# Four moves in the order of work of a hybrid mixer and expert layer

## The edit

Four edits. The first weight of the u projection is loaded after the second tile of frames and ahead of the 15 small tensors, the second one right behind them, and then come frame tiles 3 and 4. In the first half's search, VectorE's first row maximum of loop 2 follows the write of the chosen rows. The ninth early U row is multiplied after the transposes of the chosen keys and gates, its gelu comes after their copies, and VectorE reads the first keys from PSUM itself. One group in 8 is direct in place of one in 4.

```diff
-direct = lambda g: g % 4 == 3
-widened_before = lambda g: g - g // 4
+DIRECT = 8
+direct = lambda g: g % DIRECT == DIRECT - 1
+widened_before = lambda g: g - g // DIRECT
...
-    order += [(("ahead", n), None) for n in range(AHEAD)]
-    order += [(("idx", a), None) for a in range(3)]
+    order += [(("ahead", n), None) for n in range(AHEAD - 1)]
+    order += [(("idx", a), None) for a in range(3)] + [(("ahead", AHEAD - 1), None)]
...
-            for i in range(1, TT + 1):
+            def load_x(i):
                 sp.dma_start(x_first[:, i - 1, :], x[(i - 1) * P:i * P, :]).then_inc(first_landed[i], 16)
+
+            load_x(1)
+            load_x(2)
+            load_weight(sp, 0, 0)
...
             for dst, src in small_loads:
                 sp.dma_start(dst, src).then_inc(loaded, 16)
-            for n in range(branch_from1 + NW1):
+            load_weight(sp, 0, 1)
+            load_x(3)
+            load_x(4)
+            for n in range(2, branch_from1 + NW1):
                 load_weight(sp, 0, n)
...
-            for n in range(AHEAD):
+            for n in range(AHEAD - 1):
                 project(("ahead", n), hnT, DC, FIRST[1], HALF)
...
                 mm.then_inc(full_sem(name), 1)
+            project(("ahead", AHEAD - 1), hnT, DC, FIRST[1], HALF)
...
-                    pe.wait_ge(oh2_direct, g // 4 + 1)
+                    pe.wait_ge(oh2_direct, g // DIRECT + 1)
...
-            for n in range(6, AHEAD):
+            for n in range(6, AHEAD - 1):
                 gelu_ahead(n)
-            ac.sem_inc(gelu_done, AHEAD)
             ac.activation(numbers, iota[:].unsqueeze(2).to_broadcast([P, P, 4]), ACT.Copy).then_inc(numbers_ready, 1)
-            evac(("idx", 0), first_key, (0, HALF))
             evac(("idx", 1), second_key, (0, HALF))
             evac(("idx", 2), gate_chosen, (0, HALF))
+            gelu_ahead(AHEAD - 1)
+            ac.sem_inc(gelu_done, AHEAD)
...
-                if hf == 0:
-                    find_max(*heads[1][0])
                 pick_here(PH - 1)
...
                     dve.scalar_tensor_tensor(out=idx, in0=flat_picks(0), scalar=float(NKEY), in1=flat_picks(1), op0=ALU.mult,
                                              op1=ALU.add).then_inc(idx_ready, 1)
+                    find_max(*heads[1][0])
...
+            name = ("idx", 0)
+            filled(dve, name)
+            first_key = pair(name)[:, 0:HALF]
+            chain(dve.tensor_scalar(key_round, first_key, -3.5, 0.125, ALU.add, ALU.mult))
+            chain(dve.tensor_scalar(key_round, key_round, ROUND, None, ALU.add))
+            chain(dve.tensor_scalar(key_high, key_round, -ROUND, None, ALU.add))
+            dve.scalar_tensor_tensor(out=key_low, in0=key_high, scalar=-float(LOW), in1=first_key, op0=ALU.mult,
+                                     op1=ALU.add).then_inc(free_sem(name), 1)
             for a in range(3):
                 drained(dve, ("idx", a))
-            chain(dve.tensor_scalar(key_round, first_key, -3.5, 0.125, ALU.add, ALU.mult))
-            chain(dve.tensor_scalar(key_round, key_round, ROUND, None, ALU.add))
-            chain(dve.tensor_scalar(key_round, key_round, -ROUND, None, ALU.add))
-            dve.tensor_copy(key_high, key_round)
-            chain(dve.scalar_tensor_tensor(out=key_low, in0=key_round, scalar=-float(LOW), in1=first_key, op0=ALU.mult,
-                                           op1=ALU.add))
```

More of the change, by code:

```diff
@@ L249, in hybrid_program @@
         wsel = chosen[:, 0, HALF:SEQ]
-        first_key = chosen[:, 1, 0:HALF]
         second_key = chosen[:, 1, HALF:HALF + HALF // 2].bitcast(BF16)
```

## What the kernel has to compute

```python
hn = rmsnorm(h)
q, k, v, f, u, gate = split(hn @ w_in)
att = forgetting_attention(q, k, v, log_sigmoid(f + b_forget))   # 8 heads x 64
y   = s5_scan(u, ...)                                            # 32 groups, 64 complex states each
h   = h + (g0 * (att @ w_att) + g1 * glu(gelu(y))) @ w_out
hn  = rmsnorm(h)
qry = (hn @ w_query)                      # 8 heads x 2 halves x 128
v1, i1 = top_k(qry0 . keys0, 16); v2, i2 = top_k(qry1 . keys1, 16)
best, pos = top_k(v1[:, None] + v2[None, :], 16)
idx  = e1 * 128 + e2                      # one of 16384 experts
w    = softmax(best) * gelu(expert_u[idx] . hn)
h    = h + sum(w * expert_v[idx])
out  = rmsnorm(h)[16:]
```

## Where the time went without the edit

| what | value |
| --- | --- |
| time, median of 3 runs | 1661.62 us (1661.1 to 1664.15) |
| the profiled execution: its own time, its span | 1663.18 us, 1661.1 us |
| TensorE matmul busy | 1575.1 us, 95% |
| VectorE busy | 1184.5 us, 71% |
| ScalarE busy | 314.5 us, 19% |
| GpSimd busy | 886.8 us, 53% |
| DMA | 489.56 MB, mean 295 GB/s |
| chain that ended last | DMA 36%, PE 31%, DVE 15%, POOL 10% |

### One profiled run, no edit

The page is one execution under the profiler, slowest core; times in us unless marked ns, Lnnn a source line. Parts: engine busy times, 40 slices in busy tenths (PEclk is TensorE's granted clock), DMA queues, the critical chain, the costliest instruction groups (busy, mean ns, idle before and its releaser), DMA issues.

```text
span 1661.1 us, 19663 instructions
## 1 busy us (share of the span) xinstructions
PE 1575.1 (95%) x6670; PEld 1124.5 (68%) x6670; DVE 1184.5 (71%) x2464; ACT 314.5 (19%) x704; POOL 886.8 (53%) x1117
## 2 busy tenths in 40 slices
PE   7989988999899899988999999999999999999997
PEld 6667764687678668877466666666666666666664
DVE  5778698488687769899566767666666666676665
ACT  4133420221344112277000000001000000000001
POOL 6857576268685557700544444546455444545441
PEclk9999999999999999999999999999999999999999
DMA  6422244384899885300999999999999999999996
GB/s 219 129 87 90 64 140 139 114 272 140 328 406 364 326 268 171 119 1 30 361 409 409 409 409 409 409 405 403 409 409 406 409 409 409 409 409 400 409 409 271
DMA packets 139154, 489.56 MB, mean 295 GB/s; under 512 B 16544, under 2 KB 17056, under 8 KB 138928
## 3 DMA queue, kind: packets, MB, share of 16 engines
q0 software_dynamic: 73728, 268.47, 41.2%
q1 hardware_dynamic: 65328, 219.85, 35.8%
HBM read 483.53 MB, written 4.72 MB: 294 GB/s over the span
## 4 chain that ended last, share of the span: by engine, by line
DMA 36%; PE 31%; DVE 15%; POOL 10%; issue 6%; ACT 1%; SPq 1%; DVEq 0%; POOLq 0%; ACTq 0%
DMA ring<-in_expert_v,chosen 20%; DMA ring<-in_expert_rows,chosen 16%; PE pair L774 12%; PE pair L1117 5%; PE pair L1107 4%; POOL ring L743 4%; DVE temp L1440 3%; DVE ring L1566 3%; DVE ring L1563 2%; PE pair L807 2%; PE pair L786 2%; PE pair L1064 1%; POOL temp L692 1%; PE pair L1136 1%; POOL gate_all L691 1%
## 5 line engine op out<-in xcount | busy, mean ns | idle before, releaser
L743 POOL DMA_INDIRECT ring<-in_expert_rows,chosen x256 | 297.0, 1160 | 315.0 <-DVE ring L1563 170.0
L1117 PE MATMUL pair<-temp,hnT 128*128 128x512 f32 x984 | 443.4, 594 | 10.5 <-DVE hnT L1440 10.1
L1566 DVE SCALAR_TENSOR_TENSOR ring<-ring,chosen 128x1024 f32<-128x1024 f32 x256 | 328.9, 1285 | 162.1 <-DMA ring<-in_expert_v,chosen 161.0
L1107 PE MATMUL pair<-hnT,temp 128*128 128x256 f32 x1904 | 430.4, 379 | 0.0
L1107 PEld LDWEIGHTS pair<-hnT,temp 128*128 128x128 f32 x1904 | 362.5, 190 | 99.2 <-issue 56.8
L1563 DVE SCALAR_TENSOR_TENSOR ring<-ring 128x1024 f32<-128x1024 f32 x256 | 310.9, 1224 | 138.9 <-DMA ring<-in_expert_rows,chosen 138.4
L743 POOL DMA_INDIRECT ring<-in_expert_v,chosen x256 | 256.1, 1000 | 270.4 <-DVE ring L1566 244.3
L1117 PEld LDWEIGHTS pair<-temp,hnT 128*128 128x128 f32 x984 | 185.7, 190 | 199.8 <-issue 194.1
L1414 ACT ACTIVATE hnT<-pair 128x256 f32<-128x256 f32 x119 | 45.6, 383 | 783.5 <-PE pair L1107 783.5
L774 PE MATMUL pair<-hnT,gate_all 128*128 128x256 f32 x576 | 128.8, 379 | 0.0
L774 PEld LDWEIGHTS pair<-hnT,gate_all 128*128 128x128 f32 x576 | 107.7, 191 | 13.3
(11 more groups left out here) (306 smaller groups left out, 1824.6 us busy)
## 6 DMA issues: line engine op xcount, KB each, us to landing
temp<-in_expert_v SPq DMA_DIRECT2D x126, 512.0 KB, 6.7
temp<-in_expert_u SPq DMA_DIRECT2D x119, 512.0 KB, 6.8
gate_all<-in_w_query SPq DMA_DIRECT2D x27, 512.0 KB, 4.1
ring<-in_w_g SPq DMA_DIRECT2D x16, 512.0 KB, 3.6
gate_all<-in_w_g SPq DMA_DIRECT2D x11, 512.0 KB, 6.6
gate_all<-in_expert_u SPq DMA_DIRECT2D x9, 512.0 KB, 3.6
ring<-in_w_u SPq DMA_DIRECT2D x8, 512.0 KB, 4.2
ring<-in_w_k SPq DMA_DIRECT2D x8, 512.0 KB, 4.2
```

The source lines that it names most:

```text
L743: pool.indirect_dma_start(out=gathered[:, g % SLOTS, :], out_offset=None, in_=(expert_rows, expert_v_rows)[part], in_offset=bass.IndirectO ...
L1107: mm = pe.matmul(u_out[n % 2], u_in[:, n % 2, c * P:(c + 1) * P], hnT[:, c, FIRST[1]:L], start=(c == 0), stop=(c == DC - 1))
L1117: mm = pe.matmul(pairs[i][:, b * 512:(b + 1) * 512], weighed[n][:, i * P:(i + 1) * P], rows_of_v[:, b * 512:(b + 1) * 512], start=False, s ...
L1566: dve.scalar_tensor_tensor(out=fin, in0=slot, scalar=wsel[:, at:at + 1], in1=fin, op0=ALU.mult, op1=ALU.add).then_inc(row_done, 1)
```

## Measured

The edit saved 0.61% of the run time.

The changed kernel takes 1653.8 us (median of 8 runs, 1652.06 to 1657.94); the kernel before, run beside it, 1663.97 us (8 runs, 1661.1 to 1667.08). The ratio is 0.9939, with a 95% interval from 0.9925 to 0.9953: 0.61% faster, some 10.2 us (7.8 to 12.5). The forecast was 1654.4 us from 1661.62, which is 7.2 us. The profiled execution took 1653.67 us with a span of 1651.8.

A forecast was written before the change was run, and what follows sets the result against it. It took TensorE as busy up to loop 1 and pacing much of loop 2, and VectorE as bounding the one-hot stage. Gains of 1.9, 1.5, 2.3 and 1.5 sum to 7.2 us, from 1661.62 to 1654.4 us, between 1649.5 and 1658.8.

The forecast's parts named there:

- the last stage: Final sweep: its bytes and order stay, so what its start gains should reach the end.
- The start: Wait of the u projection for its weight, 12.79 to 14.72 us: about 1.9 us go and should last.
- Loop 2: Chosen rows and gathers come some 5 us sooner, but TensorE paces much of it: 1.5 us, between 0.5 and 5.
- The keys: Chosen experts to first marks: marks could begin near 704 us, not 707.1, but ScalarE's first widening starts late: 2.3 us.
- The one-hot stage: Bound by VectorE: eight groups change direct one-hots for marks, 2.1 us; counted as 1.5 us.
- a loss to ScalarE: One-hot stage: eight more widenings, 5.4 us against 15.5 of waiting; some marks wait for ScalarE, so 1.5 us counted.
- The forecast's way to a slower kernel: One-hot stage: ScalarE becomes the pace, its 15.5 us waits stay; about 10 us added, near 1664 us; slower: 0.03.

## Looking back

### Why the forecast had the right direction and too small a size

The forecast was 7.2 us of gain as a sum of four terms; 10.2 us (7.8 to 12.5) were measured. All four edits act where the profile said, but by the traces of the two kernels every term was sized too small, and losses between them that the forecast had at nothing gave a part back. That the time of 1653.8 us came within 0.6 us of the forecast 1654.4 is in part luck: the kernel before, run beside the changed one, took 1663.97 us, 2.35 more than the 1661.62 from which the forecast was counted.

**Main cause.** Waits and work ahead of the last stage were cut in four places, and the last stage kept its length (878.46 us before, 878.62 after), so the sum arrived at the end. In the traces the four are worth 3.9 us at the start (the new order of loads), 2.9 in loop 2 (its first maximum behind the chosen rows), 2.8 between the chosen keys and the first marks (the ninth U row behind the transposes, with VectorE reading the first keys itself), and 2.6 in the one-hot stage (fewer direct groups); 2.9 us were lost in between. Taken back one at a time, the start's edit cost about 2.5 us by the times, loop 2's edit 3.1, the keys' edit 3.0, none of them clear of noise by itself; for the direct groups the times showed nothing, and the stage's own length says 1.8. So the sizes rest on the traces.

**The start was sized at 1.9 us, as a wait for a weight.** That wait was there, and 1.6 us of it went. But TensorE came out of it slow: its first 11 products took 0.43 us each before, 0.22 after. With the old order put back the granted clock over those products was 0.51, the lower of the two levels (1.2 of 2.4 GHz), after TensorE had stood idle for 4.5 us. With the old order kept and 30 products of zeros in the wait, the projection took 14.90 us instead of 17.20 and the kernel was 0.16% faster (0.04 to 0.28). So the wait cost its own length and a slow stretch behind it, and the step that failed is the one that counted idle time alone. The wait does not cause all of the slow stretch, though. In five kernels with the new order (the changed one, three with one other edit taken back, and one with the new order alone) the clock first rose at 11.18, 11.25, 11.64, 15.93 and 17.13 us, their projections took 14.91, 14.91, 14.90, 16.28 and 16.59 us, and loop 1 began at 84.2, 84.2, 84.2, 85.6 and 86.5 us, against 88.1 before. The 3.9 us are thus the better case, and the worst of the five gained 1.6 us, near the forecast. With the old order and the wait left empty the projection took 17.20 and 17.83 us, longer than in any of the five. The Trainium skill, page "TensorE: Matmul & The Clock Gate", section "Part 1: The HAM clock gate", says that the array starts at half its clock, that activity raises it, and that the moment differs from run to run. The traces agree, with the moments of the first rise given above.

**Loop 2 was sized at 1.5 us because TensorE was 80 to 90% busy.** It is not TensorE that paces its first part. VectorE, on whose row maxima the loop's steps depend, waited 22.0 us for gathered rows before and 18.2 after, and from 442 to 522 us the DMA runs at 390 to 410 GB/s in both kernels, so the time in which it idles ahead of the gathers is not made up later. The loop became 2.9 us shorter (100.96 to 98.04, and 100.92 with this edit alone taken back); over the eight kernels traced, four with the edit and four without, it is 2.3 us between the means. The 4.55 us for which VectorE had stood at the first maximum did not come through in full. In the last part the forecast's reading holds: from 482 to 502 us TensorE is busy for 19.59 us or more of 20 in both kernels.

**The keys were sized at 2.3 us.** The first marks came 2.78 us sooner. About 1.1 us of that are the transposes, which began 0.06 us after the gates instead of 1.18; the rest lies between them and the marks, where VectorE now reads the first keys itself. The forecast had taken something off because the late row's products and gelu now stand ahead of ScalarE's first widening, and marks have only two buffers. The gelu did stand there (702.60 to 702.98 us), but VectorE had two first one-hots to make in that time and was not held. What the forecast left out is that TensorE, with that row to do, is less idle as the stage begins: between the transposes and the stage's products it had waited 1.35 and 2.90 us before, and 0.68 after. Its clock over 700 to 720 us was 0.83 before and 1.00 after, which is worth about 0.6 us: with this edit alone taken back the stage took 73.54 us instead of 72.91, at a clock of 0.83 again. In all eight kernels traced the spell goes with this edit: the four that have it show none there, the four without it one of 3.4 or 6.8 us.

**The one-hot stage was sized at 1.5 us, 2.1 less a loss to ScalarE.** It became 2.6 us shorter, of which some 0.6 belong to the keys' edit, as above. With one group in 4 direct again the stage was 1.8 us longer (74.74 against 72.91), so this term came near its forecast. The loss to ScalarE was smaller than the 0.6 us taken off: VectorE waited 0.4 us for it, while ScalarE's own waits for marks fell from 15.5 to 7.9 us. The forecast's way to a slower kernel, ScalarE as the pace with its waits of 15.5 us unshrunk, failed here: those waits were slack. Its price of about 10 us was also not worked out; the eight added widenings of 0.673 us come to 5.4 us.

**What the forecast had at nothing.** Between the loops 1.9 us were lost. Near the second norm of the first half 0.86 us went in a load of frames, for which VectorE waited 3.62 us instead of 2.76 and TensorE behind it 1.89 instead of 1.03, and 0.96 in a spell of the lower clock that lasted 6.8 us instead of 3.4. Neither shows as the edits' doing: of the four other kernels with the new order two had a spell of 3.4 us there and two none, and only one had the longer wait. From loop 1's first product of inputs to loop 2's first logits the changed kernel took 329.56 us in this trace, the kernel before 327.69, and the six others 325.89 to 327.58: no other trace shows this loss. Another 0.9 us went in the second merge, where TensorE waited 2.99 us for a weight of the attention branch that it had waited 2.15 for: a lead over a load that does not move is given back there. Why the load did not come sooner with the rest was not tested.

### What to carry to other kernels

Price a wait of TensorE of some microseconds by the pace of the products behind it as well as by its own length: compare the time per product of one shape before and after it. Where a loop's later part runs with a full DMA, look for the idle DMA just ahead of it; a sooner start of its transfers can be worth a good part of that idle time, even if TensorE looks busy. Where the engine that sets the pace ends another engine's idle time, as VectorE's marks ended ScalarE's 15.5 us here, that time is slack, and added work fits in it until the engine that sets the pace shows a wait of its own.

### What the runs showed that was not expected

The clock column of a stretch can read 1.00 while products of one shape take twice their time: before the first rise of the clock (19.36 us in the kernel before) there is no record, and 11 products took 4.68 us. Thirty small products of zeros, work that serves no result, made the whole kernel faster by 0.16% (0.04 to 0.28). And spells of the lower clock, 3.4 or 6.8 us long, fall on other places from trace to trace: there is one near 260 us in seven of the eight kernels and none there with the old start put back into the changed kernel. A stretch whose work no edit changes, from loop 1's first product of inputs to loop 2's first logits, took 325.89 to 329.56 us in the eight traces, so a difference of one to three us in a single trace need not have its reason in the code.
